# A hybrid decoder block on eight cores: VectorE's copies ahead of the division, one unused exponential behind each second Gelu, gate weights in quarters

## The edit

Three edits. In VectorE's iteration, `divide` comes behind the two copies `qkcopy` and `ptcopy` and no longer ahead of them. On ScalarE, each second Gelu of the S5 branch is followed by an exponential of one column into a tile that nothing reads. `dpw0` and `dpw1` are loaded in four parts each, over iterations 31 to 44, where they were loaded whole in iterations 36 and 40; `dpw2` and `dpw3` are loaded in four parts each too, at the place where they were.

```diff
+        warm = sb(top, "warm", [128, 16], F32)
@@ act_c, behind the two Gelus of a group
+                e.activation(out=warm[:, q * 8 + o:q * 8 + o + 1], in_=rs[0][:, 0:1], func=AF.Exp, scale=0.0)
@@ dve_b
                 maxima(ix)
-                if ix - 2 >= G2:
-                    divide(ix - 2)
                 if ix + 1 < NBLK:
                     qkcopy(ix + 1)
                 if ix >= 1 and not by_dma(q, ix - 1):
                     ptcopy(ix - 1)
+                if ix - 2 >= G2:
+                    divide(ix - 2)
@@ pool_b
-                if ix == 36:
-                    load_dp(e, 0)
-                if ix == 40:
-                    e.wait_ge(sg["b_proj"], N0 + 32)
-                    load_dp(e, 1)
+                if ix in DP0_AT:
+                    load_dp_part(e, 0, DP0_AT.index(ix))
+                if ix in DP1_AT:
+                    if ix == DP1_AT[0]:
+                        e.wait_ge(sg["b_proj"], N0 + 32)
+                    load_dp_part(e, 1, DP1_AT.index(ix))
@@ pe_gate_early and pe_d
-                e.wait_ge(sg[f"dp{dc // 2}_in"], 16 * (q + 1))
+                e.wait_ge(sg[f"dp{dc // 2}_in"], 64 * (q + 1))
@@ the loads
+        DP0_AT, DP1_AT = (31, 33, 35, 37), (38, 40, 42, 44)
+
+        def load_dp_part(e, dp, part):
+            cs = slice(1664 * part, 1664 * (part + 1))
+            e.dma_start(out=dpw[dp][:, cs], in_=wdp[dp][:, cs]).then_inc(sg[f"dp{dp}_in"], 16)
+
         def load_dp(e, dp):
-            e.dma_start(out=dpw[dp][:], in_=wdp[dp]).then_inc(sg[f"dp{dp}_in"], 16)
+            for part in range(4):
+                load_dp_part(e, dp, part)
```

## The computation

```python
h = rmsnorm(x, norm_mix_g)
proj = h @ w_in                                   # q, k, v; u; the two gates
for window, dilation in ((128, 1), (512, 4), (2048, 16)):
    s = q_blocks @ [k_prev, k_cur].T * 64 ** -0.5 # blocks of 128 queries
    m = max(s); p = exp(s - m); o = p @ v / sum(p)
attn = sum(softmax(lse over the three groups) * o)
y = gelu(C x_state + D u); z = y @ w_glu
ssm_out = za * sigmoid(zb)
merged = gate0 * (attn @ w_attn_out) + gate1 * ssm_out
x = x + merged @ w_out
x = rmsnorm(x + (silu(h2 @ w_gate) * (h2 @ w_up)) @ w_down)
```

## Where the time went without the edit

| what | value |
|---|---|
| median of 3 runs | 2036.32 us (2036.19 to 2144.55) |
| the profiled execution, its own time | 2039.49 us |
| its span, slowest core (core 6) | 2038.0 us |
| spans of the eight cores | 2025.0 to 2038.0 us |
| granted TensorE clock, mean by core | 0.985 (core 6) to 0.992 (core 1) |
| busy on core 6 | PE 1920.1, DVE 914.5, ACT 828.4, POOL 390.6 us |
| TensorE's share of the chain that ended last | 77% |

### Its profile

One profiled execution on the slowest core, in us unless ns is written; L12 is line 12 of the kernel. 1 busy time (PEld: TensorE's weight loads), 2 busy tenths in 40 slices (PEclk: granted clock), 3 DMA queues, 4 the chain that ended last, 5 costly groups with the idle time before them and its releaser, 6 DMA issues.

```text
span 2038.0 us, 36073 instructions; the slowest of 8 cores (2025.0 to 2038.0 us)
## 1 busy us (share of the span) xinstructions
PE 1920.1 (94%) x11310; PEld 996.5 (49%) x11310; DVE 914.5 (45%) x1962; ACT 828.4 (41%) x1694; POOL 390.6 (19%) x710
## 2 busy tenths in 40 slices
PE   4898888999999998889999999999999999999998
PEld 2565666444445666644444444444444444444443
DVE  4966678544554357754454232322323232322322
ACT  4765567434456656742242132323223132323211
POOL 4867665000003346510000200000000000000000
PEclk8998999999999999999999999999999999999999
DMA  7456557944354777682336982131302121121201
GB/s 187 117 149 161 151 183 187 175 141 140 112 127 101 160 131 190 162 184 93 109 119 110 204 162 73 39 106 32 114 11 83 52 83 63 49 96 32 93 1 63
DMA packets 154583, 231.59 MB, mean 114 GB/s; under 512 B 85792, under 2 KB 109984, under 8 KB 150560
## 3 DMA queue, kind: packets, MB, share of 16 engines
q1 hardware_dynamic: 144256, 182.62, 30.1%
q0 software_dynamic: 10144, 46.67, 13.7%
HBM read 202.27 MB, written 56.85 MB: 127 GB/s over the span
## 4 chain that ended last, share of the span: by engine, by line
PE 77%; DVE 6%; DMA 5%; issue 5%; ACT 5%; POOL 1%; SPq 1%; DVEq 0%; ACTq 0%; POOLq 0%
PE bank L1797 15%; PE bank L1804 15%; PE bank L1834 14%; PE bank L1419 9%; PE bank L873 4%; PE bank L1558 4%; PE bank L673 3%; PE bank L886 2%; PE bank L1536 2%; PE bank L1529 2%; DMA tab<-ssm_tab 2%; DMA xst<-x 1%; PE bank L1522 1%; DVE bank L1153 1%; PE bank L898 1%
## 5 line engine op out<-in xcount | busy, mean ns | idle before, releaser
L1797 PE MATMUL bank<-h2fm,wgu 128*128 128x512 bf16 x1408 | 332.6, 379 | 0.0
L1804 PE MATMUL bank<-h2fm,wgu 128*128 128x512 bf16 x1408 | 332.6, 379 | 0.0
L1775 DVE TENSOR_TENSOR actb<-silu,bank 128x512 bf16<-128x512 f32 x176 | 121.1, 688 | 425.0 <-PE bank L1804 412.2
L1834 PE MATMUL bank<-wd,actb 128*128 128x512 bf16 x1342 | 290.9, 379 | 0.5 <-DVE xr L1755 0.5
L1739 ACT ACTIVATE silu<-bank 128x512 f32<-128x512 f32 x176 | 105.1, 597 | 407.2 <-PE bank L1797 406.9
L1419 PE MATMUL bank<-h_fm,dpw 128*128 128x512 bf16 x1024 | 235.8, 383 | 6.0 <-ACT sA L1572 5.2
L1804 PEld LDWEIGHTS bank<-h2fm,wgu 128*128 128x128 bf16 x1408 | 137.8, 98 | 166.1
L1797 PEld LDWEIGHTS bank<-h2fm,wgu 128*128 128x128 bf16 x1408 | 137.7, 98 | 166.2
L1834 PEld LDWEIGHTS bank<-wd,actb 128*128 128x128 bf16 x1342 | 131.3, 98 | 159.0 <-issue 1.0
L873 PE MATMUL bank<-wg,h_fm 128*128 128x512 bf16 x768 | 189.8, 392 | 3.8 <-DMA wg<-wqkv 2.1
L1058 ACT ACTIVATE prob<-bank,ob 128x256 bf16<-128x256 f32 (+1 forms) x384 | 136.4, 427 | 95.3 <-DVE ob L1153 80.9
(11 more groups left out here) (192 smaller groups left out, 2579.7 us busy)
## 6 DMA issues: line engine op xcount, KB each, us to landing
xst<-x SPq DMA_DIRECT2D x32, 512.0 KB, 6.6
xres<-x SPq DMA_DIRECT2D x32, 512.0 KB, 5.2
x1buf<-xres SPq DMA_DIRECT2D x32, 512.0 KB, 3.9
xf<-x1buf SPq DMA_DIRECT2D x32, 512.0 KB, 4.6
xr<-x1buf SPq DMA_DIRECT2D x32, 512.0 KB, 3.6
out<-xr SPq DMA_DIRECT2D x32, 512.0 KB, 2.8
dpw<-wdp POOLq DMA_DIRECT2D x8, 1664.0 KB, 15.6
maty<-ssm_mats SPq DMA_DIRECT2D x16, 768.0 KB, 6.4
```

The lines of the kernel that those rows point to most:

```text
L1775: e.tensor_tensor(out=AC3[:, c, :], in0=silu[m % 2][:], in1=banks[2 + m % 2][:, :], op=ALU.mult).then_inc(sg["f_act"], 1)
L1797: ins = e.matmul(banks[m % 2][:, :], lhsT=W[:, kc, cs], rhs=H2[:, kc, :], start=kc == 0, stop=kc == 7)
L1804: ins = e.matmul(banks[2 + m % 2][:, :], lhsT=W[:, 8 + kc, cs], rhs=H2[:, kc, :], start=kc == 0, stop=kc == 7)
L1834: ins = e.matmul(bF[k % 3][:, :], lhsT=AC3[:, c, i * 128:(i + 1) * 128], rhs=WDF[c][:, half * 512:(half + 1) * 512], start=c == 0, stop=c ...
```

## Expected

TensorE was taken to bound the whole program, but not the blocks where the change acts. The terms 5 + 3 + 1 - 1 = 8 us gave 2028 us, between 2020 and 2036, with chance 0.98 of staying within 2%.

## Timing with the edit

The kernel needs nearly the same time, 0.20% more.

| | before | changed |
|---|---|---|
| median of 18 runs each | 2036.26 us | 2039.67 us |
| ratio, 95% interval | | 1.0020, 1.0012 to 1.0027 |
| profiled execution, span of the slowest core | 2038.0 us | 2037.2 us (core 1) |

The change makes the kernel slower by 0.2%, about 4 us, with the interval clear of 1; faster by 8 us was forecast. A ratio times 2036.3 us gives the times "by its ratio".

The account below looks back on a forecast made before the run.

Parts of the forecast that it names:

- the cap: TensorE's idle time in the last third of attention, 35 to 40 us over both sequences, limits the gain to just under 2%.
- The order, 5 us: On VectorE, moving the division's steps from in front of the copy to `qkT`, about 0.77 us, gains 5 us.
- two steps on waits: 16 TensorE waits for `qkT`, shortened by at most 0.77 us, give up to 12 us; some moves to next waits, leaving 5.
- The exponential, 3 us: On ScalarE, 16 table loads of 1.28 us move into idle time, saving about 11 us less some 3; counted 3 us.
- ScalarE's evacuations come sooner: TensorE seldom waits for the exponentials themselves, but gains 3 us because ScalarE's evacuations come earlier.
- The loads, +1 and -1 us: Quarters stop 1664 KB transfers blocking small table and matrix loads, 1 us gained; more issues on GpSimd, 1 us lost.
- counted in the 1 us: Six more GpSimd issues of about 0.6 us per sequence, six more in one iteration of the second: 1 us lost.
- The strongest way to the other side: Later division and crowded GpSimd delay fold and transposes ending attention, gates' earlier traffic meets S5 loads: slowest core 2040 us.

## Review

### Why the prediction was wrong

The forecast was 2028 us, between 2020 and 2036, as the sum of four terms: 5 us gained by VectorE's order, 3 by the exponential behind the Gelu, 1 by the smaller transfers, 1 lost by more issues on GpSimd. The kernel took 2039.7 us. The main cause is the loads in quarters, which cost about 14 us: about 9 us by the place of one quarter in a queue, and about 6 us by eight issues in a row on GpSimd. Order and exponential together gained about 10 us, near the 8 forecast for them.

- **What bounds the kernel there, and the cap.** The forecast held that TensorE has some 35 to 40 us of idle time in these blocks, and that this caps the gain just under 2%. The idle time is there, in both directions, and every measured gain was well under 2%. But idle time is not all that a change can give back there: the granted clock moved with it, as the next point shows.
- **The order, 5 us.** The mechanism was right, the size half of what it was. The division behind the copies, as the only edit, gave a ratio of 0.9949 (0.9927 to 0.9970), about 10 us. The forecast's two steps on waits held: TensorE's wait for `qkT` fell from 18.3 to 7.3 us, close to the bound of 12 us (16 waits, at most 0.77 us each), and some of it went to the next waits in line. By the mean of the eight cores, in the windows 240 to 420 and 760 to 960 us (the end of each sequence's attention and the start of its merge), the wait for `qkT` fell by 10.6 us (17.5 to 6.9) and all of TensorE's waits together by 5.8 us (41.9 to 36.1); those for the Gelus, for `vaug` and for VectorE's S5 tile `m` grew. What the term left out seems to be the clock. The second window on core 6, the slowest in both kernels, before and with the order alone (PE busy first, the granted clock third from the end):

```profile
760.00:960.00 200.00, 177.47 (x1332) 111.05 (x1333) 125.96 (x361) 105.04 (x237) 73.72 (x136) 0.97 0.65 163
```
```profile
760.00:960.00 200.00, 181.16 (x1330) 110.74 (x1328) 125.64 (x357) 103.97 (x229) 68.80 (x128) 0.99 0.64 159
```

  By the mean of the eight cores the clock rose from 0.979 to 0.991 there and from 0.976 to 0.982 in the first window. As an estimate from these means that is 0.012 of 200 us and 0.006 of 180 us, some 3.5 us, and with the 5.8 us of waits about 9 us, the gain within its interval. No run holds the clock fixed, so this split is an estimate and not shown by an experiment.
- **The exponential, 3 us.** With the loads of before and the new order, the ratio was 0.9952 with it and 0.9949 without it: nothing that can be measured. ScalarE's side came true in the main. The 16 table loads of 1.28 us moved into idle time. ScalarE then stood 24.2 us for VectorE's maxima in the first sequence, and without the exponential 23.0 us before the exponentials and 4.8 us before their table loads, 27.8 together; in the second sequence it was 17.1 against 16.4 and 5.5, 21.9 together. A part came back as a longer wait for the S5 products. First sequence, 240 to 420 us, first with the exponential, then without:

```profile
ACT prob L1060 <- DVE ob L1155: 24.2, 13, 3.8
...
ACT L758 <- PE bank L731: 7.8, 7, 4.8
```
```profile
ACT prob L1059 <- DVE ob L1154: 23.0, 12, 3.8
...
ACT L758 <- PE bank L731: 5.5, 6, 3.0
...
ACT L1059 <- DVE ob L1154: 4.8, 7, 1.1
```

  The step that failed is the one from there to TensorE, "ScalarE's evacuations come sooner": before the change TensorE stood only 1.3 us in all for the evacuated `vaug` in both windows, so little was to be had. Its wait for the Gelus was 9.4 us with and without the exponential, and all its waits together, by the mean of the eight cores, 35.1 us with and 36.1 without.

- **The loads, +1 and -1 us.** This is the step that put the time outside the range. The forecast gave the quarters 1 us for smaller transfers and took 1 us for their issues. The quarters cost about 14 us (ratio 1.0020 with them, 0.9952 with the loads of before), and as the only edit they made the kernel 0.56% slower, 11 us. The gain of 1 us did not show: with one quarter moved and two tiles whole again, but `dpw0` and `dpw1` still in quarters, the ratio was 0.9947, that of the whole loads (0.9952). The prediction priced a part by its size and its issue, and did not look at what stood ahead of the last part in its queue. Whole, `dpw1` was issued in iteration 40, three iterations ahead of `dpw2` and `dpw3`. In quarters its last part came in iteration 44, one behind them. It landed 18.0 us after its issue, behind 3.3 MB issued ahead of it; TensorE stood 6.4 us before the fifth early gate (the last gate computed ahead of the merge, from `dpw1`), and that gate then took 3.57 us for what takes 1.89 (the granted clock was 0.69 from 883 to 890 us). With that quarter moved ahead of the two tiles and nothing else changed, the wait was gone and the kernel took 0.43% less, about 9 us.
- **Eight issues in one iteration, counted in the 1 us.** The count for that iteration was right (six more than the two of before), the price was not. Over the whole kernel there are 24 more issues (32 for 8), where the forecast counted 18: it left out the first sequence's `dpw2` and `dpw3`. Eight issues of 0.54 us hold GpSimd for 4.3 us, its subtraction for the running maximum comes late, ScalarE waits 4.0 us for that ahead of its evacuations, and TensorE stands 3.4 us for the evacuated `vaug`. With the two tiles whole as well as the quarter moved, the ratio fell from 0.9977 (0.9965 to 0.9989) to 0.9947 (0.9929 to 0.9966), 6 us. With the two tiles whole alone nothing was gained (1.0026), since TensorE then waited longer for the quarter, 9.9 us.
- **The strongest way to the other side** was named with 2040 us, by the crowded GpSimd, the later division and traffic against the S5 loads. The time was met, and in part by luck: of the three causes only the first was at work, with about 6 us. The later division did no harm (as the only edit it gave 0.9949), and TensorE's new wait was for the gate weights themselves, not for an S5 load.

About the queue, the Trainium skill says in "DMA: Bandwidth & Descriptors", section "Anatomy of one DMA — SWDGE (gpsimd) path", that DMA engines wait on no semaphore and "just consume their queues". The traces fit this: issued behind the two tiles the quarter landed 18.0 us after its issue, and issued ahead of them it made nobody wait.

The account closes roughly. Order and exponential give 0.48%, the loads take 0.68%, together 0.20% slower, as measured by construction. The independent check is the sum of the order alone (-0.51%) and the quarters alone (+0.56%), which comes to 0.05% slower against 0.20% measured, inside the intervals of the two. Open is whether the quarters help the first sequence: with the new order its stretch is 84.3 to 84.8 us with them and 85.4 to 85.7 us without, with the old order 91.2 and 90.0 us, the other way round; the spread over the cores (83.4 to 89.2 us in one kernel) is larger than either. Not tested is what the exponential adds when the loads are in quarters.

### What to carry to other kernels

When a load is cut into parts, its last part is what the consumer waits for: look up what is issued ahead of that part on the same queue, not only where the first part moved. Each issue from GpSimd held it here for the same time at both sizes, so four parts cost four issues; count them in the iteration where they pile up, and follow the small instruction behind them to whoever waits for it. A wait of TensorE's can cost more than its own length, when the granted clock falls with it. And where mending one cause gains nothing, compare stretches and waits before dropping it: a second wait may have hidden it, and then only both mended show the gain.

### What the runs showed of the hardware

An issue from GpSimd took 0.54 to 0.60 us for 1664 KB and for 416 KB alike:

```profile
868.90 1.13 POOL L1455 DMA_DIRECT2D dpw<-wdp  x2
```
```profile
857.33 4.28 POOL L1461 DMA_DIRECT2D dpw<-wdp  x8
```

(before: two whole tiles, 1.13 us; changed: the same two tiles in eight quarters, 4.28 us). A quarter of the bytes did not land in a quarter of the time either: between 780 and 900 us the median from issue to landing was 8.6 us for a quarter in the changed kernel and 15.0 us for a whole tile in the kernel before, each with other traffic beside it.

Idle time was paid for twice. In the kernel with the two tiles whole and the quarter behind them, TensorE was nearly idle from 870 to 880 us and then granted half its clock, 1.2 GHz in place of 2.4 (PE busy first, the clock third from the end):

```profile
860.00:870.00 10.00, 8.86 (x73) 5.01 (x71) 7.67 (x38) 4.88 (x17) 4.02 (x10) 1.00 1.02 173
870.00:880.00 10.00, 1.95 (x16) 0.94 (x14) 2.01 (x7) 0.00 (x0) 0.15 (x1) 0.84 0.94 191
880.00:890.00 10.00, 6.64 (x17) 2.33 (x18) 0.69 (x1) 3.45 (x5) 1.12 (x2) 0.50 0.23 47
```

In the changed kernel, too, the eight matmuls behind the wait of 6.4 us took 1.7 us longer than without it (3.57 for 1.89). Together that is 8.1 us, which fits the 9 us that the moved quarter brought.

A switch of ScalarE's function from Gelu to exponential showed as 1.28 us and no more. In the kernel before:

```profile
861.83 1.08 ACT L757 ACTIVATE Y<-bank 128x512 bf16<-128x512 f32 x2
...
862.93 1.28 ACT L1058 ACT_TABLE_LOAD   x1
...
864.22 1.14 ACT L1058 ACTIVATE prob<-bank,ob 128x128 bf16<-128x128 f32 x4
```

The Gelu ends at 862.91, the load starts at 862.93, the exponential at 864.22. The Trainium skill's page "ScalarE: Activation LUTs", section "What ACT_TABLE_LOAD costs", has 1283 ns for the load, which agrees, and a drain of about 1380 ns with it, which this trace does not show; the measurement decides.
